# Attention over a paged cache: pages two rows a partition, one bias buffer, probabilities scaled on GpSimd

**Trace summary.** How to read it: one execution, slowest core, us unless ns; L and a number is a source line. 1 busy time by engine, 2 the same in 40 slices (tenths; PEclk the granted TensorE clock), 3 DMA queues, 4 the chain that set the end, 5 groups by cost and what they waited for, 6 DMA issues and landing times. The chain is left out here.

```text
span 1844.0 us, 36748 instructions
## 1 busy us (share of the span) xinstructions
PE 1752.8 (95%) x14976; PEld 1451.8 (79%) x14976; DVE 832.5 (45%) x1210; ACT 510.0 (28%) x985; POOL 626.5 (34%) x526
## 2 busy tenths in 40 slices
PE   4999999999998999989999999979999999999898
PEld 1999999999996776779999999945666666665585
DVE  2731522605535477652010001046776677666453
ACT  3210100100112212330000011026555655555511
POOL 2423223223248888623222323232122112222630
PEclk8999999999999999999999999989999999999999
DMA  9224222333156544425433345269999999997742
GB/s 347 91 67 135 91 89 96 109 115 94 53 181 240 182 139 159 133 62 140 130 76 95 96 141 165 105 194 339 328 330 321 344 330 324 331 338 255 252 129 74
DMA packets 202178, 332.81 MB, mean 180 GB/s; under 512 B 34977, under 2 KB 135994, under 8 KB 199651
## 3 DMA queue, kind: packets, MB, share of 16 engines
q1 hardware_dynamic: 172147, 288.24, 47.5%
q10 hardware_dynamic: 29864, 42.22, 6.5%
HBM read 285.95 MB, written 44.45 MB: 179 GB/s over the span
## 5 line engine op out<-in xcount | busy, mean ns | idle before, releaser
L100 PE MATMUL ps<-actH,w_hi_a 128*128 128x352 f32 x1656 | 361.8, 326 | 0.0
L86 POOL CAST w_hi_a<-w_raw_a 128x1024 fp32r<-128x1024 f32 (+1 forms) x129 | 137.1, 1063 | 661.2 <-PE ps L100 544.4
L100 PE MATMUL ps<-actH,w_lo_a 128*128 128x352 f32 x1656 | 357.0, 323 | 0.0
L100 PE MATMUL ps<-actL,w_hi_a 128*128 128x352 f32 x1656 | 356.4, 323 | 0.0
L88 POOL TENSOR_TENSOR w_lo_a<-w_raw_a,w_hi_a 128x1024 fp32r<-128x1024 f32 (+1 forms) x129 | 315.1, 2443 | 10.3
L100 PEld LDWEIGHTS ps<-actH,w_hi_a 128*128 128x128 f32 x1656 | 279.8, 189 | 13.6 <-issue 13.4
L100 PEld LDWEIGHTS ps<-actH,w_lo_a 128*128 128x128 f32 x1656 | 284.2, 188 | 0.0
L100 PEld LDWEIGHTS ps<-actL,w_hi_a 128*128 128x128 f32 x1656 | 281.0, 188 | 0.0
L2288 DVE COPY KT<-ps 128x512 f32<-128x512 f32 x128 | 88.5, 692 | 180.7 <-PE ps L1972 179.4
L1863 POOL TENSOR_SCALAR diag<-ident,rinv 128x128 f32<-128x128 f32 x128 | 75.7, 603 | 236.3 <-DVE rinv L2238 236.3
L1972 PE MATMUL ps<-ident,K 128*128 128x128 f32 x992 | 132.5, 278 | 14.7 <-PEq L154 5.6
(11 more groups left out here) (248 smaller groups left out, 2280.2 us busy)
## 6 DMA issues: line engine op xcount, KB each, us to landing
V<-in_cache_v_dram SPq DMA_DIRECT2D x128, 512.0 KB, 5.2
K<-in_cache_k_dram SPq DMA_DIRECT2D x124, 512.0 KB, 5.3
w_raw_a<-in_a_out_w_dram SPq DMA_DIRECT2D x48, 512.0 KB, 3.3
ada<-in_ada_w_dram SPq DMA_DIRECT2D x16, 1024.0 KB, 7.1
w_raw_a<-in_a_in_w_dram SPq DMA_DIRECT2D x32, 512.0 KB, 5.9
g_d<-g ACTq DMA_DIRECT2D x16, 528.0 KB, 2.7
mov_t<-g_d SPq DMA_DIRECT2D x16, 528.0 KB, 4.6
ada<-in_ada_w_dram SPq DMA_DIRECT2D x16, 512.0 KB, 4.8
```

The costliest lines, as they stand in the source:

```text
L86: pool.tensor_copy(high, raw).then_inc(w["hi_ready"], 1)
L100: mm = pe.matmul(acc[:, c, 0:CH], wt[:, j % SPL, k, :], act[:, k0 + k, c * CH:(c + 1) * CH], start=first and k == 0 and s == 0, stop=last ...
```

**Starting point.**

- time, median of 3 (lowest to highest): 1845.37 us (1844.65 to 1847.51)
- the profiled execution: its own time, span: 1845.77 us, 1844.0 us
- PE busy in the span: 1752.8 us (95%)
- DVE, ACT, POOL busy: 832.5, 510.0, 626.5 us
- DMA over the span: 332.81 MB, mean 180 GB/s
- key pages loaded in the stage, value pages: 124 and 128 loads of 512 KB

**Computes.**

```python
def forget_attend(q, q_idx, k, v, fk, fq):
    s = jnp.einsum('bqhd,bkhd->bhqk', q, k, preferred_element_type=jnp.float32) * (HEAD_DIM ** -0.5)
    s = s + (jnp.transpose(fq, (0, 2, 1))[..., :, None] - jnp.transpose(fk, (0, 2, 1))[..., None, :])
    mask = jnp.arange(k.shape[1])[None, :] <= q_idx[:, None]
    s = jnp.where(mask, s, NEG)
    p = jax.nn.softmax(s, axis=-1)
    return jnp.einsum('bhqk,bkhd->bqhd', p.astype(v.dtype), v)
...
def gather_pages(cache, page_table):
    g = cache[page_table]
    return g.reshape((g.shape[0], g.shape[1] * g.shape[2]) + g.shape[3:])
...
            o = o.reshape(bsz, n, W_B).astype(h.dtype)
            out = (o * jax.nn.silu(zg)) @ b_out_w[j]
```

**Change tried.**

- A page of the cache lies on 64 partitions with two neighbouring rows on each (8 KB of memory in one piece), and a buffer holds two pages, one on each half of the partitions. There are three such buffers for keys and three for values. A tile for a transpose or a value product is then the even or the odd rows of two pages, and the bias is read in that order.
- Turned keys lie in a ring of three pairs of tiles; before, in two buffers of four.
- The bias of the cached rows has one buffer; before, two.
- The first six pages of keys are loaded in the first stage (before, seven), and the next two pairs of pages at the start of the attention with no wait.
- `norms`, the diagonal tiles and the ones are gone. GpSimd multiplies the exponentials in place by the reciprocal row sums, one head and one row of blocks at a time, and the transposes wait for that. The reciprocals of the long row are made one head at a time.
- One output weight tile is loaded later.

```diff
@@ -58,7 +58,8 @@
 SPL = 2
 XR = 3
 KR = 3
-VR = 4
+VR = 3
+AHEAD = 6
 QUAD = 32
 TOKEN_GROUPS = ((0, 1, 2), (3, 4, 5), (6, 7, 8))
 
@@ -177,6 +178,10 @@
     vs = v_sample.rearrange("b t h d -> (b t) (h d)")
     lfp = logf_prompt.rearrange("a (t p) h -> p (a t) h", p=P)
     lfs = logf_sample.rearrange("b t h -> (b t) h")
+
+    def pair_rows(cache, g):
+
+        return cache[g].rearrange("a (k i) h d -> (a k) i (h d)", i=2)
 
     def w_tiles(mat, k0, kt, n0, n):
 
@@ -200,7 +205,8 @@
     free = keep.at
 
 
-    V_at = top - VR * D * 4
+    V_at = top - VR * 2 * D * 4
+    tail_V_at = V_at + 2 * D * 4
     LF_at = top - NPG * NB * NH * 4
     upper = Arena(LF_at)
     LF = upper.take("LF", [P, NPG, NB * NH])
@@ -210,17 +216,19 @@
     kT = early.take("kT", [P, 2, SEQ])
     Vt = early.take("Vt", [P, 2, QB, P])
     B_at = early.at
-    B = early.take("B", [P, 2, PAST + NS])
-    between_at = early.at
+    B = early.take("B", [P, 1, PAST + NS])
+    K1 = early.take("K1", [P, 2, D])
+    between_at = B_at + 2 * (PAST + NS) * 4
+    assert early.at <= between_at
     early = Arena(actL_at)
     nF = early.take("nF", [P, 2, 2, SEQ])
     K_at = early.at
-    K = early.take("K", [P, KR, D])
+    K0 = early.take("K0", [P, 2, D])
     q_s = early.take("q_s", [P, NP, NS])
     k_s = early.take("k_s", [P, NP, NS])
     early_at = early.at
 
-    K_ahead = Arena(V_at).take("K_ahead", [P, VR, D])
+    K_ahead = [Arena(tail_V_at + i * 2 * D * 4).take(f"K_ahead{i}", [P, 2, D]) for i in range(2)]
 
     ps = ctx.enter_context(nc.psum_tensor("ps", [P, 8, BANK], F32))
     acc = [ps[:, 0:3, :], ps[:, 3:6, :]]
@@ -849,8 +857,8 @@
 
                     if j == 26:
                         sp.wait_ge(w["used"], N0 + LAST_KV + 1)
-                        for t in range(KR):
-                            sp.dma_start(K[:, t], cache_k[page(t)].rearrange("a k h d -> (a k) (h d)")).then_inc(s_first, 16)
+                        for h in range(2):
+                            sp.dma_start(K0[h * HD:(h + 1) * HD], pair_rows(cache_k, page(h))).then_inc(s_first, 16)
                     elif j == 27:
                         sp.wait_ge(*stored(("k", 0)))
                         sp.wait_ge(*stored(("q", 0)))
...
@@ -883,10 +891,11 @@
                     elif j == 32:
                         sp.wait_ge(s_FG, 2)
                         sp.wait_ge(s_lout, 48)
-                        for t in range(VR):
-                            sp.dma_start(K_ahead[:, t], cache_k[page(KR + t)].rearrange("a k h d -> (a k) (h d)")).then_inc(s_first, 16)
-
-                FIRST = KR + 2 + 3 + 2 + 4 + VR
+                        for t in range(2, AHEAD):
+                            h = t % 2
+                            sp.dma_start(K_ahead[t // 2 - 1][h * HD:(h + 1) * HD], pair_rows(cache_k, page(t))).then_inc(s_first, 16)
+
+                FIRST = AHEAD + 2 + 3 + 2 + 4
                 for j in range(len(kinds)):
                     stream_weight(sp, w, N0 + j, jobs[N0 + j])
                     if j < 2:
...
@@ -1539,28 +1548,27 @@
         HG, QUAD = 4, 32
         GC = D // HG
         KG = 4
+        KT_PAIRS = 3
         NBLK = QB + 1
 
         a = Arena(between_at)
         Sb = a.take("Sb", [P, 2, 2, NBLK * P])
-        diag = a.take("diag", [P, 2, 2, 2, P])
+        v_s = a.take("v_s", [NS, D])
         z_s = a.take("z_s", [P, NP, NS])
         ogs = a.take("ogs", [P, NP, NS])
         O_sb = a.take("O_sb", [P, GC])
         PTn = a.take("PTn", [NS, HG * QUAD])
-        ones = a.take("ones64", [P, HD])
         assert a.at <= actL_at, a.at - actL_at
 
         a = Arena(early_at)
-        KT = a.take("KT", [P, 2, NP, KG * P])
+        K2 = a.take("K2", [P, 2, D])
+        KT = a.take("KT", [P, KT_PAIRS, NP, 2 * P])
         zT_at = a.at
         zT = a.take("zT", [P, 2, SEQ])
         PT = a.take("PT", [P, 2, 2, BANK])
         nmax = a.take("nmax", [P, 2, 2, 2])
         rsum = a.take("rsum", [P, 2, 2, 2])
         rinv = a.take("rinv", [P, 2, 2, 2])
-        v_s_at = a.at
-        v_s = a.take("v_s", [NS, D])
         qblk_at = a.at
         qblk = a.take("qblk", [P, NP, NB, QUAD])
         Sd_at = a.at
@@ -1573,7 +1581,8 @@
         ogp_at = a.at
         ogp = a.take("ogp", [P, 2, SEQ])
         assert a.at <= V_at, a.at - V_at
-        V = Arena(V_at).take("V", [P, VR, D])
+        V = Arena(V_at).take("V", [P, VR, 2, D])
+        K_pairs = (K1, K2, K0)
 
 
         TILE = D * 4
...
@@ -1688,21 +1697,20 @@
         s_g, s_gs, s_G, s_init = sem("s_lg"), sem("s_lgs"), sem("s_lG"), sem("s_linit")
         s_y, s_py, s_pa, s_pd = sem("s_ly"), sem("s_py"), sem("s_pa"), sem("s_pd")
         s_ss, s_var, s_std, s_scaled, s_new = (sem(n) for n in ("s_lss", "s_lvar", "s_lstd", "s_lscaled", "s_lnew"))
-        k_rows, v_rows = cache_k.rearrange("g k h d -> g k (h d)"), cache_v.rearrange("g k h d -> g k (h d)")
-
-        AHEAD = KR + VR
-
-        def page_was(t):
-
-            return t % KR if t < AHEAD + KR else t - KR
+
+        def tiles_of(m):
+
+            return 2 * m + 2
 
         sides_before = [sum(side_work(x) is not None for x in range(s)) for s in range(STEPS + 1)]
 
         loads = []
-        for t in range(PAGES):
-            if t >= AHEAD:
-                loads.append((page_was(t) + 0.3, "K", t))
-            loads.append((t + V0 - VR + 0.4, "V", t))
+        for m in range(PAGES // 2):
+            if m == AHEAD // 2 or m == AHEAD // 2 + 1:
+                loads.append((-1.0 + 0.1 * m, "K", m))
+            elif m > AHEAD // 2:
+                loads.append((2 * (0 if m == 5 else m - KR) + 1.3, "K", m))
+            loads.append((2 * (m - VR) + 1 + V0 + 0.4, "V", m))
         for p in range(NP):
             for n, what in enumerate(("q", "k", "nF0", "nF1", "Vt", "z")):
                 if p == 0 and what != "z":
...
@@ -1756,14 +1764,12 @@
                 def bias_load(j, q):
 
                     bq, g = j // NGR, j % NGR
-                    if bq == 1:
-                        sp.wait_ge(s_ones, 1)
                     sp.wait_ge(s_rowe, j - NGR + 1)
-                    if g == NGR - 1 and bq >= 2:
-                        sp.wait_ge(s_side_read, sides_before[UN * (bq - 1)] + 1)
+                    if g == NGR - 1:
+                        sp.wait_ge(s_side_read, sides_before[UN * bq] + 1)
                     n0, n1 = KG * g * P, PAST + NS if g == NGR - 1 else KG * (g + 1) * P
                     at = bq * NH + q * NH // HG
-                    sp.dma_start(B[q * QUAD:q * QUAD + NR // HG, bq % 2, n0:n1],
+                    sp.dma_start(B[q * QUAD:q * QUAD + NR // HG, 0, n0:n1],
                                  G_d[at:at + NH // HG, n0:n1].unsqueeze(1).broadcast_to([NH // HG, NT, n1 - n0])).then_inc(
                         s_B[j % 4], 16)
 
@@ -1792,22 +1798,26 @@
                     elif what[0] == "B":
                         bias_load(t, int(what[-1]))
                     elif what == "K":
-                        sp.wait_ge(s_Kt, page_was(t) + 1)
-                        sp.dma_start(K[:, t % KR], k_rows[page(t)].rearrange("a k n -> (a k) n")).then_inc(
-                            s_K[t % KR], 16)
+                        if t >= 5:
+                            sp.wait_ge(s_Kt, tiles_of(0 if t == 5 else t - KR))
+                        for h in range(2):
+                            sp.dma_start(K_pairs[t % KR][h * HD:(h + 1) * HD], pair_rows(cache_k, page(2 * t + h))).then_inc(
+                                s_K[t % KR], 16)
                     else:
                         if t >= VR:
-                            sp.wait_ge(s_pv, t - VR + 1)
-                        else:
-                            sp.wait_ge(s_Kt, KR + t + 1)
-                        sp.dma_start(V[:, t % VR], v_rows[page(t)].rearrange("a k n -> (a k) n")).then_inc(
-                            s_V[t % VR], 16)
+                            sp.wait_ge(s_pv, tiles_of(t - VR))
+                        elif t:
+                            sp.wait_ge(s_Kt, tiles_of(t))
+                        for h in range(2):
+                            sp.dma_start(V[h * HD:(h + 1) * HD, t % VR], pair_rows(cache_v, page(2 * t + h))).then_inc(
+                                s_V[t % VR], 16)
 
                 sp.wait_ge(s_pv, PAGES)
                 for k in range(EARLY, STORED):
                     gated_load(k)
-                sp.wait_ge(s_first_hi, 1)
-                sp.wait_ge(s_first_lo, 1)
+                sp.wait_ge(s_first_hi, 2)
+                sp.wait_ge(s_first_lo, 2)
+                sp.dma_start(raw[6][:, :], b_out_w[0][6 * P:7 * P, :]).then_inc(s_raw[6], 16)
                 sp.dma_start(raw[7][:, :], b_out_w[0][7 * P:8 * P, :]).then_inc(s_raw[7], 16)
                 sp.dma_start(postg[:, :], post_g[1:2, :].broadcast_to([P, D])).then_inc(s_g, 16)
                 sp.wait_ge(s_low, KD - EARLY)
@@ -1830,8 +1840,6 @@
             @block.gpsimd
             def _(pool):
```

(114 more changed lines are left out.)

**Effect.** Slower: a run takes 14.1% more time than it did.

The changed kernel takes 2106.76 us (median of 4, 2104.91 to 2113.59) against 1845.01 us before (median of 4): a ratio of 1.1414, 95% interval 1.1394 to 1.1435. It is 262 us slower.

What follows compares the result with a forecast made beforehand. The prediction took TensorE to bound the attention stage, with the DMA just able to follow. From 1845.4 us it took 14.1 for the norms and 3 at the stage's start: 1828 us, range 1815 to 1844.

Steps and rivals of the forecast that it cites:

- TensorE sets the pace in the middle of the kernel before: Middle of the attention: matmul after matmul, TensorE busy 59.3 of 60 us, DMA share 0.96, no wait for a page.
- The DMA should follow, just: Attention's page loads: 112.91 MB in 340 us could be had in 323 us, 5% less, while TensorE gives up 3%.
- The strongest way to slower: Attention rounds: GpSimd at 603 ns per 128 columns, 1.5 us lost in each of 32 rounds, 1876 us; slower 0.11.
- 32 x 0.44 = 14.1 us for the norms: Attention, TensorE: 512 `norms` matmuls in 32 rounds leave the path, 16 of them 0.44 us; nothing takes their place.
- GpSimd "ends in time": Attention rounds of 15.3 us: GpSimd scales 2 x 1152 columns, about 2.8 us per 1024, about 7 us a round.
- 3 us at the start: Attention's start: TensorE once waits 5.01 us for a key load; two more page pairs issued without wait gain 3 us.

**Why the prediction was wrong: the direction, and the step on the DMA.**

**The main cause.** A page load of the changed kernel writes 64 neighbouring partitions, the lower or the upper half, and with such loads the stage moved at 0.62 of the rate: 207 GB/s in place of 332 in the 340 us of the middle, at a DMA share of 0.98 against 0.95, with a 4,096-byte packet at 304 ns in place of 159. The stage, paced by TensorE before, became one paced by its page loads: TensorE waited 99.3 of those 340 us for pages. The time went from 1845 to 2107 us. Four runs show it. With pages one row on all 128 partitions and every other part of the change kept, the kernel took 1839.75 us. With two rows a partition and 8 KB pieces kept, but the two pages of a buffer on the even and the odd partitions, it took 1839.18 us at 339 GB/s. The kernel before with nothing but its loads made in lower and upper halves took 2062.41 us; with even and odd rows, as many loads of the same size, 1937.33 us (one run each).

Two things went along with it. The single bias buffer held up the queue of loads for 45.8 us in that stretch; with the same single buffer and pages on all partitions no such wait shows, so that wait comes with the slow loads, and what it added to them wasn't tried by itself. The granted clock of TensorE, idle for pages time and again, was 0.89 of the full one on average, part of the stretch at the lower of its two levels (1.2 in place of 2.4 GHz); before it was 1.00, and it was 1.00 again in both kernels that load at the full rate, and with a DMA share of 0.98 the loads, and not the clock, set the pace.

The Trainium skill, page "SBUF — State Buffer", section "Door 1: The DMA port swizzle", says that partitions 0 to 63 reach only 8 of the 16 ports that a transfer to 0 to 127 reaches, and the section "Can I just issue two DMAs to hit both halves?" says that one transfer to each half doesn't help, as the two serialize. The trace agrees: the lower and the upper half of each buffer were loaded by two loads, one behind the other in one queue, and the rate was 207 GB/s. The Trainium skill's figures there, 196 GB/s for 64 partitions and 328 for 128 in transfers of 1 MiB, stand close to the 207 and 332 here. The Trainium skill's sentence there that only one transfer spanning all 128 partitions reaches all ports holds here for the range and not for the number: 64 partitions with a step of two ran at 339 GB/s.

**TensorE sets the pace in the middle of the kernel before: right.** It was busy 336.5 of 340 us and waited for no page. That 0.95 of the DMA was used beside it was seen too, and it was the warning: a stage with 5% to spare in the DMA can't take a fall to 0.62 of the rate.

**"The DMA should follow, just": the step that failed.** The prediction scaled the rate of the old loads, 112.91 MB in 340 us, to the new stage, and took the piece size to be all that changed. A load's destination was left out of the sum: put at no cost, without a reason. In its place the runs showed that loads to 64 neighbouring partitions move the stage's bytes at 207 GB/s in place of 332: 70.30 MB in the 340 us of the changed kernel, at a DMA share of 0.98. The pieces were in fact harmless: at 8 KB on every second partition the kernel was as fast as at 4 KB (0.9966 and 0.9962 of the time before).

**The strongest way to slower was the wrong one.** The prediction named GpSimd without a fixed part, 4.8 us for 1,024 columns and 1876 us in all. GpSimd took 2.84 us for them in the changed kernel, and the loss came from the loads.

**32 x 0.44 = 14.1 us for the norms: right within the measurement.** The kernel before without them and their product took 0.9936 of its time, 11.8 us less (8.5 to 15.3). Part of the count may go to ScalarE. The longest pieces of the chain in the middle (start, length), first of the kernel before, then without the norms:

```profile
1363.82 1.72 PE ps L1990 x16
...
1619.69 1.72 PE ps L1990 x16
```

```profile
1432.02 2.11 ACT Sd L2181 x2
...
1620.02 2.11 ACT Sd L2181 x2
```

They repeat every sixteen steps, which hold four rounds: (1619.69 - 1363.82) / 4 = 64.0 us before and (1620.02 - 1432.02) / 3 = 62.7 us without the norms, 1.3 us less, where the prediction's four times 0.44 us make 1.76. The exponential of a cached sequence, 2.11 us on ScalarE, is among the longest pieces there now and was not before.

**GpSimd "ends in time": half right.** The estimate of 2.8 us for 1,024 columns was met by this row of the changed kernel with one row a partition (columns: count, busy us, mean ns of one, idle before):

```profile
L1869 POOL TENSOR_SCALAR Sb<-Sb,rinv 128x1024 f32<-128x1024 f32 x16 | 45.6, 2851 | 20.0 <-DVE rinv L2236 20.0
...
L1869 POOL TENSOR_SCALAR Sb<-Sb,rinv 128x128 f32<-128x128 f32 x16 | 9.5, 605 | 2.2 <-DVE rinv L2236 2.2
```

In the middle, where a round takes over 15 us, it is hidden. At the stage's two ends rounds have less beside them, and the transposes wait for it: leaving the scaling out saved 8.5 us, by the chains some 4 of them up to 1311 us and some 3 behind 1623 us, where GpSimd also splits output weights. So even with pages on all partitions the change gives only 0.9962 of the time, 7 us less: some 12 for the norms, less 8.5 for the scaling, and some 4 that are not clear of the scatter and were not told apart (the order of loads at the start, the single bias buffer).

**3 us at the start: over-sized, and taken from a row that was misread.** The prediction took the 5.01 us of a key load at the start of the attention for a wait of TensorE. They are the load's time from issue to landing, and TensorE turned another page meanwhile. These are its waits from 1195 to 1262 us (total us, times, longest), first of the kernel before, then of the changed kernel with pages on all partitions:

```profile
PE ps L1972 <- DMA K<-in_cache_k_dram: 3.6, 2, 2.5
PE ps L1972 <- DVE KT L2288: 3.0, 4, 1.0
```

```profile
PE ps L1969 <- DVE KT L2293: 5.4, 6, 1.6
```

The waits for key loads, 3.6 us, are gone, but those for VectorE's copies of turned keys, which the prediction didn't look at, rose by 2.4: 1.2 us are left. In the changed kernel itself TensorE waited 8.0 us for key loads there.

**What to carry to other kernels.**

Before a tile's layout is changed, write down for each load which partitions one DMA writes, not only how large its pieces are; here a stage whose buffers were filled half by half by two loads ran at 207 GB/s in place of 332. If a tile must hold two sources, put them on interleaved partitions (here even and odd) and take the order up where the data is read; that cost no measurable time here (1839.18 us against 1839.75 with each source on all partitions). And where a wait is moved from TensorE to another engine, look at the ends of the stage as well as its middle.

**What the runs showed of the hardware that was not expected.**

- Loads to a half slow their neighbours in the same queue too: 512-byte packets, none of them of a page, went from 27 to 52 ns. Stores from ScalarE's queue were slowed far less: their 4,096-byte packets took 185 ns in place of 159, and 159 where the kernel before had its loads made in halves.
- Loads to 64 partitions ran at the full rate here when these were every second one: 339 GB/s, with 309 ns for a packet of 8,192 bytes, against 609 ns to 64 neighbouring ones.
- Two loads of 256 KB in place of one of 512 KB cost 92 us in the kernel before although their packets were as fast as before (159 ns for 4,096 bytes) and the DMA share fell to 0.82. The queue that issues them hardly waited for a buffer any more (2 us in the 340 of the middle, 100 before), so it seems to have run late; that was not tried by itself.
- GpSimd's product with a scalar for each partition took 605 ns for 128 columns and 2851 ns for 1,024: (2851 - 605) / 896 = 2.5 ns a column and some 0.3 us besides, an estimate.
